# A hybrid decoder layer on eight cores: front seams reordered, the gate projection moved into the scan stage

## The chip, the cores and the metric

One Trainium2 chip; the program runs on eight NeuronCores, each on its own part of the batch, with no traffic between them. Time is device microseconds of the slowest core, the median of the runs. The engines are TensorE (PE, with its weight loads as PEld), VectorE (DVE), ScalarE (ACT), GpSimd (POOL) and SyncE (SP). SP issues most DMAs; POOL issues those that cast f32 weights to bf16 on the way.

## The reference, cut to what matters

```python
h = rms_norm(x, norm1_g) * (1 + scale_m) + shift_m      # modulation from silu(c) @ w_ada
z = h @ w_in                                            # [S5 u | gMLP u | gMLP v | g_a | g_b]
y5, state = s5_scan(s5_u, ...)                          # complex diagonal state space, 32 groups
za  = gelu(y5) @ w_s5_glu + b_s5_glu
y_a = za[..., :D] * sigmoid(za[..., D:])
v   = layer_norm(gelu(gm_v))                            # rows; returned for the samples
s   = causal_mix(w_sp, v) + b_sp                        # 8 heads, 128 x 128 per chunk
y_b = (gelu(gm_u) * s) @ w_gm_out                       # gelu(gm_u) is "the gate" below
merged = sigmoid(g_a) * y_a + sigmoid(g_b) * y_b
x = x + gate_m * (merged @ w_out)                       # then a gated ConvFFN and a last norm
```

## The kernel before, in words

A core holds T = 2176 rows: 2048 prompt rows in 16 tiles of 128 and one tile of 128 sample rows (16 samples of 8). Five stages run one after the other with a barrier between them; inside a stage each engine runs its own list in the order in which it is written, and waits on semaphores. Nothing moves over a barrier unless it was issued ahead of it.

**Front** (`stage_front`). It turns the S5 parameters into the matrices LA, LC and KC, the sine and cosine tables (`table_angle` on DVE, the sine on ACT, then a DMA to `scr_tab`), the modulation (`mod`, L249, `modulation`), and x into the normed, transposed `hT`: `turn(b)` is L291, for four tiles eight groups of four matmuls against a diagonal `dg`, the groups evicted in turn by ACT (L400) and DVE (L603). `proj(b)` (L316) makes the S5 input `uT`. `la_kc(i)` is a pair of L259 and L266. `row(j)` (L326) makes four modulation rows, whose 2 MB of weights each come by POOL's queue into one buffer. A table's store must have landed before DVE writes the next table.

**S5** (`stage_s5`). Eight scans on DVE (n = 0 to 7, L1053 to L1086), each fed by `la(n)` on TensorE (L857) and a table load by SP (L775). After every second scan TensorE computes `y(q)` (L903, L909, eight steps, ACT takes the gelu of each). `mod(j)` (L867) is a modulation row. The banks: scans 0 to 3, y 4 and 5, `mod` 6, transposes 7.

**Mix** (`stage_mix`). A list `SCHED` of steps "gm" 0 to 18 and 40 items. Step n runs on TensorE `mix(n-2)` (L1271), `u_proj(n-1)` (L1280, 32 matmuls, the gate) and `v_proj(n)` (L1287); on ACT `normed(n-1)` (vb), the gate's gelu (gu, L1415) and the gelu of v (vg, L1421); on DVE the norm's statistics, the spatial mix's gain and offset (L1469) and the product with gu (L1477); on POOL one power. Item (m, b) is a 128-column piece of the merge for 512 rows: L1324, L1329, L1334, L1339, L1345. Items 0 to 5 stand behind steps 7, 9, 11, 13, 15 and 17, the others behind step 18. The stage first loads its constants by SP (12 DMAs from L1239 to L1244), and TensorE waits for all of them at L1297.

**Output** (`stage_out`): per tile one output projection (L1608), residual, norm and transpose, with four x buffers; POOL issues the first four pairs of up-projection weights (`load_wu`, L1141) at once. **FFN** (`stage_ffn`) is the convolutional feed-forward part.

Of the kernel before, what the change touches and what calls it, by code (L numbers as in the profile page):

```python
# [7 lines left out]
F32 = mybir.dt.float32  # L8
# [8 lines left out]
NT = 17  # L17
# [36 lines left out]
def stage_front(nc, K):  # L54
    pb, pp, ident, hT, uT = K.pb, K.pp, K.ident, K.hT, K.uT
    with contextlib.ExitStack() as ph:
# [33 lines left out]
        nr = mk("s5nr", [128, 16]); den = mk("s5den", [128, 16]); t16 = mk("s5t16", [128, 16])  # L90
# [41 lines left out]
        rbad = mk("bada_row", [17, 512]); rrow = ktmp[0:17, :, :].rearrange("p a c -> p (a c)")  # L132
# [12 lines left out]
        with nc.Block() as block:  # L145
            @block.sync
            def _(e):
# [4 lines left out]
                e.dma_start(out=dn, in_=K.sd.rearrange("(q g) h -> q (g h)", q=4)).then_inc(s_an, 16)  # L152
                for ri, src in enumerate((K.cre, K.cim)):
                    for v in range(2):
                        e.dma_start(out=Cn[ri][:, :, v, :], in_=src.rearrange("(b g) h p -> (g h) b p", b=4)).then_inc(s_C, 16)
                for ri, src in enumerate((K.bre, K.bim)):
                    e.dma_start(out=Bn[ri], in_=src.rearrange("(pr gi) p h -> pr (gi p h)", gi=2)).then_inc(s_B, 16)
# [8 lines left out]

                def table_out(qq):
# [3 lines left out]
                for t in range(NX, NT):  # L171
                    e.wait_ge(s_tr, 8 * ((t - NX) // 4 + 1))
                    e.dma_start(out=xt[t % NX][:], in_=K.x[t * 128:(t + 1) * 128, :]).then_inc(s_x[t % NX], 16)
                    if t == 11 or t == 15:
                        table_out(t // 4 - 2)
                table_out(2)
                table_out(3)
# [37 lines left out]
            def _(e):  # L215
# [10 lines left out]
                e.wait_ge(s_C, 64)  # L226
                for ri in range(2):
                    for b in range(4):
                        ins = e.transpose(pb[6 + ri][:, b * 128:(b + 1) * 128], Cn[ri][:, b, :, :].rearrange("p a b -> p (a b)"), ident[:])
                ins.then_inc(s_tps, 1)  # L230
                e.wait_ge(s_B, 32)
                for ri in range(2):
                    for h in range(16):
                        ins = e.transpose(pb[1 + ri][:, h * 16:(h + 1) * 16], Bn[ri].rearrange("p (c h) -> p h c", h=16)[:, h, :], ident[0:16, 0:16])
                ins.then_inc(s_Bps, 1)
                e.wait_ge(s_col, 112)
                e.transpose(pb[3][:, 0:24], bgr, ident[0:24, 0:24])
                for k in range(4):
                    e.transpose(pb[3][:, 24 + k * 44:24 + (k + 1) * 44], wcn[:, k, :], ident[0:44, 0:44])
                e.transpose(pb[3][:, 200:216], bgn, ident[0:16, 0:16]).then_inc(s_tps, 1)  # L240
                e.wait_ge(s_cT, 1)

# [9 lines left out]
                def la_kc(i):  # L252
# [15 lines left out]
                    ins.then_inc(s_kps, 1)  # L268
                e.wait_ge(s_acol, 2)
# [33 lines left out]
                def proj(b):  # L303
# [8 lines left out]
                    for q in range(4):  # L312
                        if 4 * b + q >= 2:
                            e.wait_ge(s_ua, 4 * b + q - 1)
                        for k in range(8):
# [3 lines left out]
                def row(j):  # L319
                    e.wait_ge(s_rw, 16 * (j + 1))  # L320
                    if j:
                        e.wait_ge(s_rev, j)
                    else:
                        e.wait_ge(s_la, 8)
                    for k in range(8):
                        ins = e.matmul(pb[4][0:17, :], K.cT[:, k, :], wad[1][:, k, :], start=(k == 0), stop=(k == 7))  # L326
                    ins.then_inc(s_rps, 1)
                turn(0)
# [1865 lines left out]
```

## Time and profile before

| | us |
|---|---|
| median of 3 runs (lowest, highest) | 1246.95 (1246.86, 1265.28) |
| the profiled execution | 1244.29 |
| its span, slowest of 8 cores | 1242.8 |
| spans of the 8 cores | 1224.3 to 1242.8 |
| busy: PE, DVE, ACT, POOL | 1054.0, 764.9, 500.3, 341.0 |

The page says that TensorE is busy 85% of the span. That is a mean over five stages with different limits: the page's slices show 2 to 7 tenths in the first quarter and 9 in the rest. Start us in the rows further down count from the span's start; "[10.35 <- X]" is idle time ahead of an instruction and what ended it.

### The profile page before, as it was taken

The numbers are of one execution on the slowest core, as the hardware profiler recorded it, in microseconds if no ns is written. First come the engines' busy times: TensorE is split into PE (matmuls) and PEld (weight loads), VectorE is DVE, ScalarE is ACT, GpSimd is POOL, SyncE is SP. The second block draws the span as 40 slices with busy tenths as digits, with TensorE's granted clock in tenths as the row PEclk, the third lists the DMA queues.
The fourth block names the chain that finished last, engine by engine and source line by source line (L and its number), as shares of the span: only waits on it lengthen the run. The fifth ranks groups of instructions, "written<-read, shape, count | busy, mean of one in ns | idle before, by whom it ended". The sixth has DMA issues, their size and how long they took to land. (4 is left out here: it accounts for less than half of the span.)

```text
span 1242.8 us, 19046 instructions; the slowest of 8 cores (1224.3 to 1242.8 us)
## 1 busy us (share of the span) xinstructions
PE 1054.0 (85%) x6544; PEld 564.4 (45%) x6544; DVE 764.9 (62%) x1228; ACT 500.3 (40%) x733; POOL 341.0 (27%) x315
## 2 busy tenths in 40 slices
PE   2577574388499999999986889979999999997997
PEld 2566342244266554444443334434444455554443
DVE  5674462889256664555457957757622799997332
ACT  2534531055334444554434544434411455553111
POOL 3000111221300011211020057646422555552222
PEclk9888877577799999999998989999999999999999
DMA  9682436744640024563099669998522777750222
GB/s 188 115 170 69 87 70 133 135 92 100 97 80 2 1 33 54 75 83 47 1 200 278 234 119 127 144 122 83 51 102 102 119 69 69 68 52 14 79 102 102
DMA packets 179499, 120.23 MB, mean 97 GB/s; under 512 B 126404, under 2 KB 163044, under 8 KB 179340
## 3 DMA queue, kind: packets, MB, share of 16 engines
q0 software_dynamic: 148336, 52.47, 39.4%
q1 hardware_dynamic: 31068, 66.53, 16.8%
q8 instruction: 54, 0.88, 0.3%
q14 instruction: 41, 0.34, 0.1%
HBM read 147.28 MB, written 23.61 MB: 138 GB/s over the span
## 5 line engine op out<-in xcount | busy, mean ns | idle before, releaser
L1851 PE MATMUL pp<-hT,gy_region 128*128 128x512 bf16 (+1 forms) x1408 | 309.9, 380 | 10.2 <-DMA gy_region<-w_up 8.6
L1851 PEld LDWEIGHTS pp<-hT,gy_region 128*128 128x128 bf16 x1408 | 136.0, 97 | 175.0 <-issue 14.5
L1863 PE MATMUL pp<-wdn,aT 128*128 128x512 bf16 x748 | 163.5, 382 | 2.2 <-DVEq L2037 2.2
L1755 POOL TENSOR_TENSOR aT<-Cg,Cv 128x1024 bf16<-128x1024 f32 (+1 forms) x44 | 103.4, 2349 | 72.5 <-DVE Cv L1967 40.3
L1863 PEld LDWEIGHTS pp<-wdn,aT 128*128 128x128 bf16 x748 | 73.5, 98 | 91.5 <-issue 4.7
L1767 POOL TENSOR_TENSOR x1t<-x1t,yt 128x512 f32<-128x512 f32 x34 | 43.1, 1266 | 133.0 <-DVE yt L2004 133.0
L1915 ACT ACTIVATE junk<-x1t 128x1024 bf16<-128x1024 f32 x17 | 18.0, 1056 | 148.1 <-POOL x1t L1767 148.1
L1888 ACT ACTIVATE Cv<-pp,bcv,wc 128x1024 f32<-128x1024 f32 (+1 forms) x44 | 52.8, 1199 | 52.0 <-PE pp L1851 51.8
L1141 POOL DMA_DIRECT2D gy_region<-w_up x44 | 41.2, 937 | 110.5 <-POOLq L1210 48.9
L1888 ACT ACTIVATE Cg<-pp,bcv,wc 128x1024 f32<-128x1024 f32 (+1 forms) x44 | 52.9, 1202 | 46.0 <-PE pp L1851 45.8
L1506 DVE SCALAR_TENSOR_TENSOR tB<-tB,tZ 128x512 f32<-128x512 f32 (+1 forms) x40 | 24.4, 611 | 75.6 <-ACT tZ L1392 75.6
L1324 PE MATMUL pp<-hT,wga 128*128 128x512 bf16 (+1 forms) x320 | 66.9, 353 | 2.1 <-DMA wyb<-w_gm_out 2.1
L1339 PE MATMUL pp<-hT,wgb 128*128 128x512 bf16 (+1 forms) x320 | 65.4, 347 | 0.0
L1608 PE MATMUL pp<-wo_gated,mergedT 128*128 128x512 bf16 x256 | 59.7, 389 | 1.6 <-PEq L1210 1.6
L2004 DVE TENSOR_TENSOR yt<-pp,gf_bc 128x512 f32<-128x512 f32 x34 | 23.4, 688 | 56.6 <-PE pp L1863 54.5
L1904 ACT ACTIVATE Cg<-Cg 128x1024 f32<-128x1024 f32 (+1 forms) x44 | 46.1, 1049 | 22.0 <-DVE Cg L1967 20.4
L291 PE MATMUL pp<-dg,xt 128*128 128x128 f32 x256 | 36.4, 311 | 17.3 <-ACT hT L400 10.7
L1958 DVE SCALAR_TENSOR_TENSOR Cg<-pp,wc,Cg 128x1023 f32<-128x1023 f32 x22 | 28.2, 1282 | 35.1 <-ACT Cg L1888 35.1
L1324 PEld LDWEIGHTS pp<-hT,wga 128*128 128x128 bf16 x320 | 29.1, 99 | 33.1 <-issue 3.7
L291 PEld LDWEIGHTS pp<-dg,xt 128*128 128x128 f32 x256 | 35.7, 225 | 18.2 <-issue 17.8
L1388 ACT ACTIVATE tA<-pp 128x512 f32<-128x512 f32 (+1 forms) x40 | 21.3, 533 | 54.2 <-PE pp L1324 54.2
L857 PE MATMUL pp<-uT,LA 32*128 32x272 bf16 x256 | 25.4, 372 | 20.5 <-DVE fin_s L1062 12.8
(330 smaller groups left out, 1892.9 us busy)
## 6 DMA issues: line engine op xcount, KB each, us to landing
gy_region<-w_up POOLq DMA_DIRECT2D x88, 256.0 KB, 6.6
xt<-x SPq DMA_DIRECT2D x17, 512.0 KB, 8.8
xtB<-x SPq DMA_DIRECT2D x17, 512.0 KB, 6.0
x_scratch<-xtB SPq DMA_DIRECT2D x17, 512.0 KB, 6.4
x1t<-x_scratch SPq DMA_DIRECT2D x17, 512.0 KB, 3.4
y<-x1t SPq DMA_DIRECT2D x17, 512.0 KB, 2.6
wad<-w_ada POOLq DMA_DIRECT2D x8, 1024.0 KB, 11.9
wdn<-w_down POOLq DMA_DIRECT2D x8, 704.0 KB, 20.8
```

What stands on the lines that cost most here:

```text
L291: ins = e.matmul(pb[g % 3][:, tt * 128:(tt + 1) * 128], xt[t % NX][:, k * 128:(k + 1) * 128], dg[t % NX][:], start=True, stop=True)
L1141: e.dma_start(out=K.wu[n % K.NW][:, :, 0, :], in_=cw(K.wup[:, i * 128:(i + 1) * 128])).then_inc(K.s_wu[n % K.NW], 16)
L1324: ins = e.matmul(pb[0][:, 0:tn], wga[r][:, k, :], hT[:, k, t0:t0 + tn], start=(k == 0), stop=(k == 7))
L1339: ins = e.matmul(pb[1][:, 0:tn], wgb[r][:, k, :], hT[:, k, t0:t0 + tn], start=(k == 0), stop=(k == 7))
L1608: ins = e.matmul(pb[2 * (t % 2) + h], mergedT[:, k, t * 128:(t + 1) * 128], w[:, k, h * 512:(h + 1) * 512], start=(k == 0), stop=(k == 7))
L1755: e.tensor_tensor(aT[:, i, 0:m], Cg[n % 2][:, 0:m], Cv[n % 2][:, 0:m], ALU.mult).then_inc(s_at, 1)
L1767: e.tensor_tensor(x1t[m % 2][:, sl], x1t[m % 2][:, sl], yt[:, sl], ALU.add).then_inc(s_yr, 1)
L1851: ins = e.matmul(ps[:, c0:c0 + n_], W[:, k, half, :], h2T[:, k, t0 + c0:t0 + c0 + n_], start=(k == 0), stop=(k == 7))
L1863: ins = e.matmul(ps[:, h * 512:(h + 1) * 512], aT[:, kc, loc:loc + 128], wdn[:, kc, h * 512:(h + 1) * 512], start=(kc == 0), stop=(kc == 21))
L1888: e.activation(C[:, 0:m], pp[at[un] % 4][:, halo:halo + m], AF.Identity, bias=bcv[:, c:c + 1], scale=wc[:, c, 2:3]).then_inc(s_tap, 1)
L1904: e.activation(Cg[n % 2][:, 0:m], Cg[n % 2][:, 0:m], AF.Gelu_apprx_tanh).then_inc(s_ge, 1)
L1958: e.scalar_tensor_tensor(C[:, 1:NA], ps[:, 0:NA - 1], wc[:, c, 1:2], C[:, 1:NA], ALU.mult, ALU.add).then_inc(s_t1, 1)
```

## The change

It has five parts.

1. **Front, order.** `mod(0)` and `mod(1)` run before the turned B and C; `mod(2)`, `mod(3)` and `modulation` run after two `la_kc` instead of four; the remaining `la_kc`, `turn`, `proj` and `row` are interleaved anew, and ACT takes the statistics of tiles 8 to 11 ahead of `la(4)` and those of 12 to 15 ahead of `la(6)`; the four tables are made last on DVE and ACT; the x loads no longer stand behind table stores on SP.
2. **S5, the gate.** The 17 tiles' `u_proj` and gelu move here as `gate(t)`, in groups between `y` and `mod`, through bank 6; SP stores each to `scr_gate` (256 KB, f32). `mod` goes to bank 7 and shares it with the transposes. `y(q)` is cut in two around the next `la`. POOL loads the gate's weights first, once the first table and the states have landed.
3. **S5, constants.** The mix's 12 constant DMAs are issued in this stage.
4. **Mix.** `u_proj` and its gelu are gone; SP loads the gate of tile t once the product of tile t-2 is done.
5. **Output.** Seven x buffers instead of four; the sample rows' broadcasts come at tile 6; `load_wu(n)` waits for tile 6 + 2n.

```diff
 # stage_front, TensorE
+                e.wait_ge(s_cT, 1)
+                mod(0)
+                mod(1)
...
                 e.wait_ge(s_acol, 2)
                 e.wait_ge(s_CT, 10)
-                e.wait_ge(s_wc, 4)
-                mod(0)
-                mod(1)
-                for i in range(4):
-                    la_kc(i)
+                la_kc(0)
+                la_kc(1)
                 mod(2)
                 mod(3)
...
                 turn(0)
+                la_kc(2)
+                la_kc(3)
+                turn(1)
+                proj(0)
+                row(0, 0)
                 la_kc(4)
                 la_kc(5)
-                turn(1)
+                turn(2)
+                proj(1)
+                row(1, 1)
                 la_kc(6)
                 la_kc(7)
-                proj(0)
-                turn(2)
-                row(0)
-                proj(1)
                 turn(3)
-                row(1)
                 proj(2)
+                row(2, 2)
                 turn_sample()
-                row(2)
                 proj(3)
                 proj(4)
-                row(3)
+                row(3, 4)
 # stage_front, ACT
+                row(0)
+                stats(range(8, 12))
+                la(4)
+                la(5)
+                evict(2)
+                u_evict(1)
+                row(1)
+                stats(range(12, 16))
+                la(6)
+                la(7)
+                evict(3)
...
+                row(2)
+                table(0)
+                u_evict(3)
+                u_evict(4)
+                table(1)
+                row(3)
+                table(2)
+                table(3)
 # stage_front, DVE
+                evict(3)
+                diag(16)
+                table_angle(0)
+                lc_group(0)
+                sample()
                 table_angle(1)
                 lc_group(1)
-                evict(3)
-                diag(16)
                 table_angle(2)
                 lc_group(2)
 # stage_s5, SP
+                def gate_out(ts_):
+                    for t in ts_:
+                        e.wait_ge(s_gu, t + 1)
+                        e.dma_start(out=K.scr_gu[t], in_=gus[t % 2][:]).then_inc(s_go[t % 2], 16)
                 for n in range(2, 8):
                     e.wait_ge(s_tfree, n - 1)
                     tables(n)
...
+                    gate_out({2: (0, 1), 3: (2, 3, 4), 4: (5, 6), 5: (7, 8), 6: (9, 10), 7: (11, 12)}[n])
 # stage_s5, TensorE
+                def gate(ts_):
+                    for t in ts_:
+                        if t == 0:
+                            e.wait_ge(K.s_wGM, 16)
+                        else:
+                            e.wait_ge(s_gu, t)
+                        for q in range(4):
+                            for k in range(8):
+                                ins = e.matmul(pb[6][:, q * 128:(q + 1) * 128], wGM[:, k, q * 128:(q + 1) * 128], hT[:, k, t * 128:(t + 1) * 128],
+                                               start=(k == 0), stop=(k == 7))
+                        ins.then_inc(s_ups, 1)
                 la(2)
                 past(1)
+                gate(range(3))
+                mod(4)
+                y(0, range(3))
                 la(3)
-                y(0)
+                y(0, range(3, 8))
+                gate(range(3, 6))
                 mod(5)
                 la(4)
                 fin_rows(0)
                 past(2)
+                gate(range(6, 8))
+                y(1, range(3))
                 la(5)
-                y(1)
+                y(1, range(3, 8))
+                gate(range(8, 11))
 # stage_mix, SP
+            gate_in(0)
+            gate_in(1)
...
+            for t in range(2, NT):
+                e.wait_ge(s_yg, t - 1)
+                gate_in(t)
 # stage_mix, TensorE and ACT
-                if 1 <= n <= NT:
-                    u_proj(n - 1)
-                    e.wait_ge(s_ups, t + 1)
-                    e.activation(gu[t % 2][:], pb[5], AF.Gelu_apprx_tanh).then_inc(s_u, 1)
 # stage_out
-        NX = 4
+        NX = 7
                 for n in range(K.NW):
+                    e.wait_ge(s_x1, 2 * (6 + 2 * n) + 2)
                     K.load_wu(e, n)
```

TensorE's list in the front stage, from the second pair of modulation matmuls on, before (L249 `mod`, L291 `turn`, L259 and L266 `la_kc`, L316 `proj`, L326 `row`):

```order
L249 MATMUL pp<-cT,wad 128x17 x64
L291 MATMUL pp<-dg,xt 128x128 x32
L259 MATMUL pp<-ident,gy_region 128x128 x8
L266 MATMUL pp<-CP,gy_region 128x128 x8
L259 MATMUL pp<-ident,gy_region 128x128 x8
L266 MATMUL pp<-CP,gy_region 128x128 x8
L291 MATMUL pp<-dg,xt 128x128 x32
L259 MATMUL pp<-ident,gy_region 128x128 x8
L266 MATMUL pp<-CP,gy_region 128x128 x8
L259 MATMUL pp<-ident,gy_region 128x128 x8
L266 MATMUL pp<-CP,gy_region 128x128 x8
L316 MATMUL pp<-hT,wad 128x512 x32
```

The same place in the changed kernel (L227 `mod`, L284 `turn`, L237 and L244 `la_kc`, L311 `proj`, L318 `row`):

```order
L227 MATMUL pp<-cT,wad 128x17 x64
L284 MATMUL pp<-dg,xt 128x128 x32
L237 MATMUL pp<-ident,gy_region 128x128 x8
L244 MATMUL pp<-CP,gy_region 128x128 x8
L237 MATMUL pp<-ident,gy_region 128x128 x8
L244 MATMUL pp<-CP,gy_region 128x128 x8
L284 MATMUL pp<-dg,xt 128x128 x32
L311 MATMUL pp<-hT,wad 128x512 x32
L318 MATMUL pp<-wad,cT 17x512 x8
L237 MATMUL pp<-ident,gy_region 128x128 x8
L244 MATMUL pp<-CP,gy_region 128x128 x8
L237 MATMUL pp<-ident,gy_region 128x128 x8
```

The pair of `la_kc` ahead of the second turn is an earlier one (it was 4 and 5, it is 2 and 3), and the first projection and row come before the next pair.

TensorE's list in the S5 stage, from the last step of y(0) to the first of y(1), before (L909 and L903 `y`, L867 `mod`, L857 `la`, L887 `fin_rows`, L880 `past`):

```order
L909 MATMUL pp<-HS,LC 32x272 x8
L867 MATMUL pp<-wadB,cT 17x512 x8
L857 MATMUL pp<-uT,LA 128x272 x32
L887 MATMUL pp<-ident,fin_s 32x128 x4
L880 MATMUL pp<-ident,past_rows 128x32 x11
L857 MATMUL pp<-uT,LA 128x272 x32
L903 MATMUL pp<-uT,KC 128x272
```

The same place in the changed kernel (L942 and L936 `y`, L885 `gate`, L898 `mod`, L873 `la`, L920 `fin_rows`, L913 `past`):

```order
L942 MATMUL pp<-HS,LC 32x272 x8
L885 MATMUL pp<-hT,wGM 128x128 x96
L898 MATMUL pp<-wadB,cT 17x512 x8
L873 MATMUL pp<-uT,LA 128x272 x32
L920 MATMUL pp<-ident,fin_s 32x128 x4
L913 MATMUL pp<-ident,past_gy 128x32 x11
L885 MATMUL pp<-hT,wGM 128x128 x64
L936 MATMUL pp<-uT,KC 128x272
```

Three gates stand between y(0) and the `la` that feeds scan 4, and two more ahead of y(1); the `la` of scan 5 stands behind the third step of y(1).

SP's list in the S5 stage, from the load of table 3 to that of table 5, in the changed kernel; before, only the two table loads and one load of past rows stood here:

```order
L772 DMA E<-scr_tab 128x2x512
L797 DMA bsp<-gm_b_sp 64x128 x4
L777 DMA scr_gate<-gate_out_1643 128x512
L777 DMA scr_gate<-gate_out_1644 128x512
L777 DMA scr_gate<-gate_out_1643 128x512
L772 DMA E<-scr_tab 128x2x512
L797 DMA bsp<-gm_b_sp 64x128 x4
L780 DMA past_gy<-scv 32x1408
L777 DMA scr_gate<-gate_out_1644 128x512
L777 DMA scr_gate<-gate_out_1643 128x512
L772 DMA E<-scr_tab 128x2x512
```

The load of table 4 now stands behind the store of gate 4, and that of the past rows behind four more constants.

## Rows read from the trace of the kernel before

**Rows 1.** Stages by window: start:end, length, busy of each engine, clock, DMA share, GB/s

```profile
0.00:205.40 205.40, 121.66 (x844) 95.55 (x846) 116.64 (x234) 81.40 (x138) 26.58 (x30) 0.87 0.56 117
205.40:325.20 119.80, 79.35 (x766) 45.04 (x767) 88.87 (x134) 43.85 (x48) 19.70 (x23) 0.70 0.53 102
325.20:626.30 301.10, 283.29 (x1978) 152.89 (x1979) 161.02 (x340) 133.34 (x226) 43.18 (x62) 0.97 0.34 48
626.30:721.00 94.70, 72.37 (x408) 34.78 (x408) 66.47 (x89) 41.44 (x69) 7.17 (x10) 0.91 0.88 233
```

**Rows 2.** Front stage, TensorE in order of time: start, us, line, tiles, [idle]

```profile
45.72 1.95 PE L266 MATMUL pp<-CP,gy_region 128*128 128x128 f32 x16
65.58 5.57 PE L291 MATMUL pp<-dg,xt 128*128 128x128 f32 x32 [1.68 <-DVE dg L597]
114.05 7.07 PE L316 MATMUL pp<-hT,wad 128*128 128x512 bf16 x32
120.96 7.31 PE L291 MATMUL pp<-dg,xt 128*128 128x128 f32 x64
```

**Rows 3.** Front stage, DVE: the last table and the group behind it

```profile
181.68 2.55 DVE L469 TENSOR_TENSOR E<-F 128x1024 f32<-128x1024 f32 x2 [3.29 <-DMA scr_tab<-E]
189.91 2.90 DVE L576 TENSOR_TENSOR LC<-wvt 64x512 bf16<-64x512 f32 x4
```

**Rows 4.** Front stage, ScalarE rows, and a DMA issue with its us to landing

```profile
106.78 1.04 ACT L380 ACTIVATE junk<-xt 128x1024 bf16<-128x1024 f32 x1
194.48 2.19 ACT L393 ACTIVATE E<-E,nhalf 128x1024 f32<-128x1024 f32 x2
scr_tab<-E SPq DMA_DIRECT2D x8, 512.0 KB, 3.3
```

**Rows 5.** S5 stage, TensorE: the three modulation rows that follow y(0), y(1), y(2)

```profile
265.14 1.89 PE L867 MATMUL pp<-wadB,cT 128*17 128x512 bf16 x8
286.11 1.89 PE L867 MATMUL pp<-wadB,cT 128*17 128x512 bf16 x8
311.66 1.89 PE L867 MATMUL pp<-wadB,cT 128*17 128x512 bf16 x8
```

**Rows 6.** S5 stage, DVE: start of scans 3 and 4

```profile
254.36 1.22 DVE L1053 TENSOR_TENSOR P_pair<-pp,E 128x1024 f32<-128x1024 f32 x1 [0.31 <-DVE fin_p L1086]
269.17 1.22 DVE L1053 TENSOR_TENSOR P_pair<-pp,E 128x1024 f32<-128x1024 f32 x1 [4.64 <-PE pp L857]
```

**Rows 7.** Mix stage, TensorE: the gate projection of one tile at either clock

```profile
342.27 3.57 PE L1280 MATMUL pp<-hT,wGM 128*128 128x128 bf16 x32
359.18 1.95 PE L1280 MATMUL pp<-hT,wGM 128*128 128x128 bf16 x32
```

**Rows 8.** S5 stage, table loads: issue to landing

```profile
DMA to landing us min/median/max: 5.0/6.4/11.8
```

**Rows 9.** Mix stage, TensorE: the wait for constants, and the first spatial mix

```profile
342.11 0.23 PE L1297 MATMUL pp<-ident,lng_rows 4*128 4x4 f32 x1 [10.35 <-DMA lng_bc<-gm_ln_g]
350.49 0.41 PE L1271 MATMUL pp<-WmT,vb 128*64 128x128 bf16 x8
```

**Rows 10.** Mix stage: one step by ScalarE, then one item and pair by TensorE

```profile
363.49 0.59 ACT L1421 ACTIVATE vg<-pp 128x512 f32<-128x512 f32 x1
367.56 0.58 ACT L1415 ACTIVATE gu<-pp 128x512 f32<-128x512 f32 x1
368.04 0.59 ACT L1421 ACTIVATE vg<-pp 128x512 f32<-128x512 f32 x1
...
382.48 0.41 PE L1271 MATMUL pp<-WmT,vb 128*64 128x128 bf16 x8
390.31 1.89 PE L1324 MATMUL pp<-hT,wga 128*128 128x512 bf16 x8
396.45 0.41 PE L1271 MATMUL pp<-WmT,vb 128*64 128x128 bf16 x8
```

**Rows 11.** Output stage, DVE waiting for x: us in total, times, longest

```profile
DVE xtB L1650 <- DMA xtB<-x: 16.1, 3, 10.2
```

More of the change, by code:

```diff
@@ L165, in _ @@
                     e.dma_start(out=xt[t][:], in_=K.x[t * 128:(t + 1) * 128, :]).then_inc(s_x[t], 16)
-                def table_out(qq):
+                for t in range(NX, NT):
+                    e.wait_ge(s_tr, 8 * ((t - NX) // 4 + 1))
+                    e.dma_start(out=xt[t % NX][:], in_=K.x[t * 128:(t + 1) * 128, :]).then_inc(s_x[t % NX], 16)
+                for qq in range(4):
                     for ti in range(2):
@@ L224, in _ @@
                 ins.then_inc(s_tps, 1)
[L226 to L241, printed above, removed]
                 def mod(j):
@@ new lines, in sample @@
+                def sample():
+                    nonlocal n
+                    e.wait_ge(s_v, n)
+                    for h in range(2):
+                        e.wait_ge(s_tr, 33 + h)
+                        gs_ = modT[:, 8 + 4 * h:12 + 4 * h, 1:17].unsqueeze(3).to_broadcast([128, 4, 16, 8])
+                        e.tensor_tensor(smt[h], pb[h].rearrange("p (k n j) -> p k n j", k=4, j=8), gs_, ALU.mult).then_inc(s_smp, 1)
+                    for h in range(2):
+                        e.wait_ge(s_smp, h + 1)
+                        sh_ = modT[:, 4 * h:4 * h + 4, 1:17].unsqueeze(3).to_broadcast([128, 4, 16, 8])
+                        e.tensor_tensor(hT[:, 4 * h:4 * h + 4, 2048:T].rearrange("p k (n j) -> p k n j", j=8), smt[h], sh_, ALU.add).then_inc(s_smp, 1)
@@ L761, in stage_s5 @@
         s_out = K.sem("s_out")
+        gus = [at(nc, "gate_out%d" % i, [128, 512], F32, PRE_AT + 10752 + 2048 * i) for i in range(2)]
+        s_ups, s_gu = K.sem("s_u_psum"), K.sem("s_gate")
+        s_go = [K.sem("s_gate_out_slot%d" % i) for i in range(2)]
         PAST = {1: 0, 2: 1, 4: 2, 6: 3}
@@ L911, in y_outer, with y @@
                     ins.then_inc(s_yps, 1)
-                def y(q):
-                    for j in range(8):
+                def y(q, js):
+                    for j in js:
                         y_inner(q, j)
@@ L943, in _ @@
                 past(3)
+                gate(range(11, 13))
+                y(2, range(3))
                 la(7)
-                y(2)
+                y(2, range(3, 8))
+                gate(range(13, 16))
+                for j in range(6):
+                    y_inner(3, j)
                 mod(7)
                 fin_rows(2)
-                for j in range(6):
-                    y_inner(3, j)
                 e.wait_ge(s_hs0, 4)
@@ L956, in _ @@
                     y_outer(3, j)
+                gate(range(16, 17))
                 fin_rows(3)
@@ L989, in y, with gate @@
                         e.activation(out, pb[y_bank(q, j)][:, 0:NCH], AF.Gelu_apprx_tanh).then_inc(s_y, 1)
+                def gate(ts_):
+                    for t in ts_:
+                        e.wait_ge(s_ups, t + 1)
+                        if t >= 2:
+                            e.wait_ge(s_go[t % 2], 16 * (t // 2))
+                        e.activation(gus[t % 2][:], pb[6], AF.Gelu_apprx_tanh).then_inc(s_gu, 1)
                 turned(sT[:].rearrange("p a r n -> p (a r n)"), pb[7])
                 past(0)
+                past(1)
+                gate(range(3))
                 mod(4)
-                past(1)
                 y(0)
+                gate(range(3, 6))
                 mod(5)
@@ L997, in _ @@
                 past(2)
+                gate(range(6, 8))
                 y(1)
+                gate(range(8, 11))
                 mod(6)
@@ L1001, in _ @@
                 past(3)
+                gate(range(11, 13))
                 y(2)
+                gate(range(13, 16))
                 mod(7)
@@ L1005, in _ @@
                 y(3)
+                gate(range(16, 17))
                 fin_rows(3)
```

298 lines of the change are left out of this document (142 added, 156 removed).

## The prediction, made before the changed kernel was run

> **What bounds the kernel now.** First I cut the span into its five stages by windows and looked at who works in each [rows 1]. Only the mix is full of TensorE (283.3 of 301.1 us). The front (205.4 us) has no engine over 60% and the S5 stage (119.8 us) has DVE at 74% and TensorE at 66% with a granted clock of 0.70: both are chains of hand-overs. In the output stage DVE works 66.5 of 94.7 us and the DMA share is 0.88. The FFN (the last 521.8 us of the 1242.8) is not touched. Then I read each stage in order of time, engine by engine, to see which wait ends last there. In the front the reader is to see how late the first turn comes, at 65.6 us [rows 2], and that the last table with its cosine group only ends at 192.8 [rows 3]. In S5, scans follow each other every 10.2 us with a 0.31 us hand-over, but scan 4 waited 4.64 us for TensorE [rows 6], so TensorE is close behind DVE. In the mix, a step without an item takes 4.55 us on ScalarE and two steps with an item 13.97 us on TensorE [rows 10]. The sum below is made against the profiled execution (1244.3 us); the median is 2.7 us above it, so I add 2.7 at the end.
>
> **Front: 15 us less.** Modulation matmuls 2 and 3 move ahead of two `la_kc`; the second `la_kc` ended at 47.7 and the first turn began at 65.6 [rows 2]. With 1.8 for the matmuls moved ahead and DVE's short operations behind them the turn begins near 49.9. From there to the last prompt tile's eviction TensorE has four turns of 7.3 us, six `la_kc` of 3 us and about 1 us of hand-over each, two projections of 7.1 [rows 2] and two rows of 1.9: 29.2 + 24 + 14.2 + 3.8 = 71.2. One turn at half clock, as the first was (32 matmuls in 5.6 us), adds 3.8. ScalarE now takes four sums of squares (1.04 us each [rows 4], near 1.5 with what follows) ahead of `la(4)` and of `la(6)`: 2 x 6 = 12 that TensorE waits. So the last eviction is at 49.9 + 87 = 136.9. Then comes a new tail, since all four tables stand behind it on DVE. A table and its group take 11.1 us (181.7 to 192.8) [rows 3]. Each next table waits for the sine, 2.2, and the store, 3.3, of the one before [rows 4]: 2.3 + 11.1 + 4.2, then 3 x 11.3 = 51.5. That gives 188.4, and the barrier's 2.5 gives 190.9 against 205.4: 14.5, say 15. The bounds are 5 (every turn slow) and 28 (no wait for statistics, DVE's own sum alone).
>
> **S5: 25 us more.** The 17 gates are 32 matmuls each, 1.8 us at full clock (2.4 GHz) or 3.6 at half (1.2 GHz) [rows 7]. They pass through one bank, so gate t + 1 waits for the gelu of gate t, 0.58 us [rows 10] and two hand-overs, together 0.83 (an estimate from the 0.31 of [rows 6]). Five gates per two scans, in groups of three and two, cost 5 x 1.8 + 3 x 0.83 = 11.5 us. Before, the distance from the end of y(0) to that of y(1) was 21.0 us [rows 5], nearly two scans. TensorE has almost nothing to give in it, since `la`, y, `mod` and the turned rows are serial with ScalarE's gelus. So I take TensorE as the bound: 32.5 us per two scans. The gate's weights are asked for later than the first table, which no longer shares the queues with them; scans 0 and 1 come some 6 us earlier, the first three gates fill the wait for the third `la`, and y(0) ends at 259 instead of 265.1. Then y(1) ends at 291.5 and y(2) at 324. The old tail from there to the stage's end was 325.2 - 311.7 = 13.5 [rows 1, 5]; gates 13 to 15 add 7.0, and gate 16 with its gelu 2.4. SP issues four constants ahead of the past rows that TensorE needs before gate 6: 3 more. The stage ends at 350, 25 later. Bounds: 0 if the gates hid entirely, and 50 at half clock (below).
>
> **Mix: 29 us less.** TensorE no longer waits 10.35 us for the constants; the first spatial mix was at 350.5 [rows 9]. With the slow gate projection (3.6) gone too, and the masks on DVE now ending last, I place it at 338.3: 12.2. Removing the gate does not give 1.8 us a step. In a step without an item ScalarE's loop (gelu of v, statistics on DVE, the power on POOL, shift, normed v) is the bound, and only the gate's place in it goes, 368.04 - 367.56 = 0.48 us [rows 10]. Steps 3 to 7 give 5 x 0.48, and 1.8 once where item 0 follows: 4.2. A pair with an item (6.14 us from 390.31 to 396.45) was TensorE's, 13.97. TensorE alone would now need 10.4, one item plus one loop of 4.07 makes 10.2, and DVE must finish the item's merge before the shift, so I take 11.3: 5 x 2.67 = 13.4. The sample tile's path gives back 0.6. Sum 29.2; bounds 20 and 41 (17 x 1.8 + 10.35). The gate's loads, 256 KB each, are issued two steps (8.1 us) ahead of their use; a table load of twice the size landed in 6.4 us at the median [rows 8]. Without that cover each would cost up to 3 us.
>
> **Output: 13 us less.** DVE waited 16.1 us in three waits for x [rows 11]; the longest, 10.2, comes when the fourth buffer's load sits behind eight weight loads. Seven buffers and weights that start at tile 6 remove it. Some 3 of the 16.1 lie beside TensorE's first projections and give nothing. The same bytes still pass; at a share of 0.88 [rows 1] a few us may return. Bounds 8 and 15.
>
> Sum: 1244.3 - 15 + 25 - 29 - 13 = 1212.3, and 2.7 for the median: **1215**.
>
> **The rule weighed.** Rows show the same 32 matmuls at 3.57 and 1.95 us [rows 7], the slow ones behind 10.35 us of idle time [rows 9]. The Trainium skill, "TensorE: Matmul & The Clock Gate", Part 1 (the HAM clock gate), says that the default state is throttled and activity releases the throttle. By that rule gates put into idle time also speed up their neighbours; this is what rival A builds on.
>
> **The rivals.** A, the gates hide: S5 has 40 us in which TensorE is idle, its clock is 0.70 [rows 1], and 17 x 1.8 = 31 us would fit. If y, `la` and `mod` run at full clock, two scans stay at 21 and the stage at 120: 1215 - 25 = 1190. Against it: scan 4 already waited for TensorE. B, S5 stays at half clock: a gate costs 3.6, and `la` and y more; about 15 us more per two scans, 50 over the stage. Half of that gives 1240, no difference that counts. C, the front's gain is eaten by its tail (tables one after another behind ScalarE's rows): 1215 + 15 = 1230. D, the other side: SP's table loads stand behind stores of gates, so each of six scans waits for issue to landing, 5.0, 6.4 or 11.8 us [rows 8]. At 6.4 this is 38, 1253; at 11.8, 71, 1286. It decides where a load is issued later than its `la` ends; as I place them, each is issued 5 us before that, so it holds only if loads are at their slowest.
>
> **How the numbers follow.** About 2% is what a measurement of this kernel can tell from no change, so faster means under 1222. My forecast has 0.58 (its own range 1203 to 1227, of which 0.50 under 1222), A 0.17, B 0.09, C 0.09, D 0.07. Faster: 0.50 + 0.17 = 0.67. Within 2%: 0.08 + 0.09 + 0.09 = 0.26. Slower: 0.07. The range 1188 to 1240 takes in A, C and half of B, and leaves out D and the rest of B and A.
>
> **What would show it.** In the changed profile: the first turn near 50 and the S5 stage starting near 191; in S5, y ends 32 us apart with DVE waiting for `la` on TensorE (right) or 21 apart (A), a clock under 0.75 (B), or DVE waiting for the table's DMA (D); in the mix no wait at the constants, steps of 4.1 us and pairs of 11.3; in the output stage no wait of 10 us. The forecast is wrong if S5 does not grow, or if a step of the mix loses 1.8 us.

## The result, and the profile after

| | before | after |
|---|---|---|
| median of 5 runs, us | 1246.95 | 1234.12 |
| ratio (95% interval) | | 0.990 (0.9871 to 0.993) |
| the profiled execution, us | 1244.29 | 1233.4 |
| its span, slowest core | 1242.8 | 1231.9 |
| spans of the 8 cores | 1224.3 to 1242.8 | 1212.6 to 1231.9 |

The change makes the kernel 1.0% faster. The prediction said 2.6%. Some executions of every kernel run at a lower clock on one die and take some per cent longer; the ratios leave them out, the medians of the first row do not. These are the stages by window of the kernel after, as in [rows 1], with the same columns (the FFN is the last row):

```profile
0.00:193.90 193.90, 116.45 (x844) 90.71 (x846) 116.88 (x234) 77.19 (x134) 25.43 (x30) 0.88 0.58 124
193.90:347.90 154.00, 109.23 (x1310) 79.03 (x1311) 85.41 (x134) 53.10 (x65) 19.27 (x23) 0.80 0.54 117
347.90:627.50 279.60, 259.31 (x1433) 124.42 (x1434) 159.26 (x340) 123.57 (x209) 43.14 (x62) 0.96 0.41 63
627.50:711.40 83.90, 69.89 (x408) 33.86 (x408) 66.17 (x89) 41.23 (x69) 7.18 (x9) 0.95 0.98 263
711.40:1231.90 520.50, 498.99 (x2552) 236.62 (x2552) 332.18 (x431) 199.30 (x253) 244.20 (x193) 0.98 0.64 91
```

Three stages got shorter by 11.5, 21.5 and 10.8 us, and S5 got 34.2 us longer. TensorE's busy time in S5 rose by 29.9 us and fell in the mix by 24.0, so the work moved as planned; the stage lengths did not follow it one for one.

The cores of one run differ by 19 us, so a stage of one core is a rough measure. For the comparisons below I took each stage on all eight cores, from its first TensorE row to that of the next stage, and then the median of the eight. The ratio beside it is that of the runs to the runs of the kernel before on the same chip; differences of ratios are turned into microseconds by the 1247 us of the kernel before.

| kernel | front | S5 | mix | output | FFN | ratio (95%) |
|---|---|---|---|---|---|---|
| before | 203.3 | 117.7 | 298.5 | 94.9 | 518.7 | 1 |
| after | 195.3 | 149.5 | 276.7 | 82.5 | 519.4 | 0.990 (0.987 to 0.993) |
| after_again | 195.1 | 148.7 | 276.1 | 82.7 | 519.2 | 0.991 (0.987 to 0.994) |
| front_only | 194.8 | 118.4 | 300.9 | 94.8 | 518.4 | 0.994 (0.993 to 0.996) |
| out_only | 203.7 | 117.5 | 299.6 | 81.8 | 516.8 | 0.991 (0.989 to 0.993) |
| late_constants | 195.6 | 109.4 | 302.4 | 83.8 | 521.3 | 0.980 (0.977 to 0.982) |
| no_gate_move | 194.3 | 109.3 | 292.7 | 82.7 | 518.5 | 0.969 (0.967 to 0.971) |
| gates_left_out | 196.2 | 108.8 | 278.7 | 84.3 | 520.5 | 0.962 (0.959 to 0.964) |
| gate_half_work | 197.2 | 135.5 | 279.7 | 84.3 | 520.7 | 0.984 (0.982 to 0.987) |
| gate_two_banks | 196.7 | 142.8 | 278.4 | 82.2 | 518.8 | 0.989 (0.986 to 0.991) |
| sync_order | 197.1 | 142.0 | 277.9 | 83.2 | 520.7 | 0.988 (0.984 to 0.992) |
| stats_first | 194.0 | 148.1 | 317.0 | 82.0 | 519.4 | 1.021 (1.019 to 1.024) |
| gates_in_front | 203.5 | 109.2 | 281.3 | 82.4 | 519.0 | 0.970 (0.967 to 0.973) |
| gates_in_tail | 196.9 | 109.4 | 277.7 | 82.1 | 520.0 | 0.957 (0.954 to 0.960) |

Stages whose code is the same in several kernels show how well such a median repeats: the new front lies between 194.0 and 197.2, S5 with the change's gates between 148.1 and 149.5 (after, after_again, stats_first), S5 without gates between 108.8 and 109.4, the mix without the gate's work between 276.1 and 279.7.

**Front.** TensorE in order of time, against [rows 2]:

```profile
51.19 1.00 PE L227 MATMUL pp<-cT,wad 128*128 128x17 bf16 x32 [2.18 <-DMA wad<-w_ada]
53.84 9.10 PE L284 MATMUL pp<-dg,xt 128*128 128x128 f32 x64 [1.65 <-DVE dg L585]
94.25 1.37 PE L237 MATMUL pp<-ident,gy_region 128*128 128x128 f32 x8 [4.62 <-ACT LA L382]
133.13 8.11 PE L284 MATMUL pp<-dg,xt 128*128 128x128 f32 x64 [1.41 <-DVE dg L585]
193.86 3.81 PE L873 MATMUL pp<-uT,LA 32*128 32x272 bf16 x32 [24.75 <-PEq L46]
```

The first turn begins at 53.8 instead of 65.6. The wait for a weight (2.18) and the two of ScalarE's squares (4.62 and one more of 4.95) are all there. The last row is the one to remember: TensorE idles 24.75 us at the end of the front, behind DVE's tables (23.1 to 25.4 us on the eight cores).

**S5.** TensorE in order of time:

```profile
226.96 3.59 PE L885 MATMUL pp<-hT,wGM 128*128 128x128 bf16 x32
231.39 3.56 PE L885 MATMUL pp<-hT,wGM 128*128 128x128 bf16 x32 [0.84 <-ACT gate_out L1038]
235.79 1.95 PE L885 MATMUL pp<-hT,wGM 128*128 128x128 bf16 x32 [0.84 <-ACT gate_out L1038]
237.66 1.90 PE L898 MATMUL pp<-wadB,cT 128*17 128x512 bf16 x8
259.01 1.90 PE L898 MATMUL pp<-wadB,cT 128*17 128x512 bf16 x8
...
267.07 1.35 PE L913 MATMUL pp<-ident,past_gy 32*128 32x32 f32 x11 [3.66 <-DMA past_gy<-scv]
```

L885 is a gate, L898 a modulation row. The first two gates run at 1.2 GHz and take 3.6 us where the third takes 1.95. Then there is a hand-over of 0.84 us to ScalarE and back ahead of each further gate of a group, and 3.66 us of waiting for past rows that SP issued behind constants. What DVE waits for in S5, the longest groups (us in total, times, longest):

```profile
DVE P_pair L1109 <- PE pp L873: 28.5, 4, 9.6
DVE P_pair L1109 <- DMA E<-scr_tab: 12.6, 2, 8.2
```

Before the change the first of these was 4.6 us in one wait [rows 6]. Now four of the eight scans wait for `la` on TensorE. The table wait of 8.2 us (scan 5) is rival D's mechanism on one scan; y(2), which needs that scan, did not wait for it. At the end of the stage SP and TensorE show this:

```profile
307.17 34.41 SPq L777 DMA_DIRECT2D scr_gate<-gate_out  x6
341.67 0.38 SPq L807 DMA_DIRECT2D s_re<-st_mod_rows  x1
345.80 0.41 SPq L811 DMA_DIRECT2D p_im<-fin_p_rows  x1
```

```profile
341.90 0.27 PE L1003 MATMUL pp<-ident,fin_p 128*32 128x128 f32 x1 [1.02 <-ACT st_mod_rows L1020]
347.87 0.59 PE L1342 MATMUL pp<-wGM,hT 128*128 128x512 bf16 x1 [5.71 <-PEq L768]
```

SP holds the state stores behind the last gates' stores and issues ten of them in a row from 341.7 on; the barrier is 5.71 us wide where it was 2.87 before:

```profile
325.20 3.56 PE L1287 MATMUL pp<-wGM,hT 128*128 128x512 bf16 x8 [2.87 <-PEq L771]
```

**Mix.** TensorE: the first spatial mix, and two pairs with an item:

```profile
361.82 0.64 PE L1334 MATMUL pp<-WmT,vb 128*64 128x128 bf16 x8
...
397.37 0.41 PE L1334 MATMUL pp<-WmT,vb 128*64 128x128 bf16 x8 [0.82 <-DVE stmp L1515]
408.68 0.41 PE L1334 MATMUL pp<-WmT,vb 128*64 128x128 bf16 x8 [0.82 <-DVE stmp L1515]
420.33 0.41 PE L1334 MATMUL pp<-WmT,vb 128*64 128x128 bf16 x8 [1.17 <-DVE stmp L1515]
```

The first spatial mix comes 13.9 us into the stage (25.3 before), and a pair takes 11.3 us (once 11.7; 13.97 before). A step without an item, on DVE:

```profile
378.45 0.16 DVE L1501 SCALAR_TENSOR_TENSOR nmr<-mv,rstd 128x1 f32<-128x1 f32 x1 [0.99 <-POOL rstd L1290]
378.62 1.12 DVE L1515 SCALAR_TENSOR_TENSOR stmp<-pp,lng_col,mix_offset 128x128 f32<-128x128 f32 x4
379.92 0.69 DVE L1523 TENSOR_TENSOR ygT<-stmp,gu 128x512 bf16<-128x512 f32 x1 [0.17 <-DVE stmp L1515]
380.53 0.69 DVE L1487 BATCH_NORM_STATS2 st<-vg 128x6 f32<-128x512 f32 x1
381.39 0.18 DVE L1492 BATCH_NORM_AGGREGATE mv<-st 128x2 f32<-128x6 f32 x1 [0.17 <-DVE st L1487]
381.68 0.15 DVE L1495 TENSOR_SCALAR mv<-mv 128x1 f32<-128x1 f32 x1
382.82 0.16 DVE L1501 SCALAR_TENSOR_TENSOR nmr<-mv,rstd 128x1 f32<-128x1 f32 x1 [0.99 <-POOL rstd L1290]
```

The step is 4.37 us (382.82 - 378.45), and DVE is in all of it, with only its own hand-overs and POOL's power between. In the kernel before, the same DVE rows made a step of 4.55 us, and the statistics began 0.10 us after ScalarE's vg [rows 10] had ended:

```profile
368.73 0.69 DVE L1441 BATCH_NORM_STATS2 st<-vg 128x6 f32<-128x512 f32 x1
```

So the gate's gelu, which stood ahead of vg, held this chain up by 0.18 us a step and no more.

**Output.** The counterpart of [rows 11]: 7.0 us in two waits for x instead of 16.1 in three.

```profile
DVE xtB L1697 <- DMA xtB<-x: 7.0, 2, 5.0
```

### The profile page after: what moved, and what is told of

It reads as the page before. It is cut to its first block and busy times, and to the rows that moved or that the text cites. A ratio compares the mean times of both kernels' runs of the same rounds, so it can differ in the third digit from the quotient of the medians.

```text
span 1231.9 us, 19121 instructions; the slowest of 8 cores (1212.6 to 1231.9 us)
## 1 busy us (share of the span) xinstructions
PE 1053.9 (86%) x6544; PEld 564.6 (46%) x6544; DVE 759.9 (62%) x1228; ACT 494.4 (40%) x729; POOL 339.2 (28%) x315
## 5 line engine op out<-in xcount | busy, mean ns | idle before, releaser
L1898 PEld LDWEIGHTS pp<-hT,gy_region 128*128 128x128 bf16 x1408 | 136.6, 98 | 172.1 <-issue 12.5
L1655 PE MATMUL pp<-wo_gated,mergedT 128*128 128x512 bf16 x256 | 57.5, 379 | 1.6 <-PEq L1272 1.6
L873 PE MATMUL pp<-uT,LA 32*128 32x272 bf16 x256 | 22.3, 339 | 35.9 <-PEq L46 24.8
L885 PE MATMUL pp<-hT,wGM 128*128 128x128 bf16 x544 | 39.6, 240 | 8.8 <-ACT gate_out L1038 8.8
L1342 PE MATMUL pp<-wGM,hT 128*128 128x512 bf16 x136 | 38.8, 437 | 6.0 <-PEq L768 5.7
L1393 PEld LDWEIGHTS pp<-hT,wgb 128*128 128x128 bf16 x320 | 29.0, 98 | 30.2
```

What stands on the lines that cost most here:

```text
L885: ins = e.matmul(pb[6][:, q * 128:(q + 1) * 128], wGM[:, k, q * 128:(q + 1) * 128], hT[:, k, t * 128:(t + 1) * 128], start=(k == 0), stop= ...
L1393: ins = e.matmul(pb[1][:, 0:tn], wgb[r][:, k, :], hT[:, k, t0:t0 + tn], start=(k == 0), stop=(k == 7))
L1655: ins = e.matmul(pb[2 * (t % 2) + h], mergedT[:, k, t * 128:(t + 1) * 128], w[:, k, h * 512:(h + 1) * 512], start=(k == 0), stop=(k == 7))
L1898: ins = e.matmul(ps[:, c0:c0 + n_], W[:, k, half, :], h2T[:, k, t0 + c0:t0 + c0 + n_], start=(k == 0), stop=(k == 7))
```

## The experiments

### One part alone: front_only, out_only

The kernel before, with the whole of the new `stage_front`, or the whole of the new `stage_out`, in place of the old; nothing else.

> The kernel before with the front stage of the change alone. By the two traces the S5 stage should start 11 to 12 us earlier and nothing else change: 1247 - 11.5 = 1235.5. By my forecast 15 earlier: 1232. A rival: the front's gain is given back in S5, whose first scans wait for tables and past rows by DMA: 1244 or more.

Measured: 0.994, so 7.2 us. The front falls by 8.5 at the median core, but S5 grows by 0.7 and the mix by 2.4. The part is worth half of the 15 that I gave it.

> The kernel before with the output stage of the change alone (seven buffers, weights from tile 6 on, late sample constants). By the two traces the stage falls from 94.7 to about 84: 1247 - 11 = 1236; by my forecast 1234. A rival: the FFN's first weights come later and give part back: 1240 or more.

Measured: 0.991, 11.1 us; the stage falls by 13.1. The term of 13 was right: 13.1 by the stage, 11.1 by the ratio.

### The gate move undone: no_gate_move

```diff
 # S5: gate() on TensorE and ScalarE, gate_out() on SP, and their waits
-                gate(range(3))
...
-                gate(range(16, 17))
 # mix, TensorE, and the gelu on ScalarE as in the kernel before
-            gate_in(0)
-            gate_in(1)
+                if 1 <= n <= NT:
+                    u_proj(n - 1)
```

> The changed kernel with the gate projection and its gelu put back into the mix (no scratch, no loads); new front, early constants and new output stage stay. Theory 1 (the move costs its whole length in S5, since TensorE is serial there): S5 falls from 154.0 to about 107 (17 gates of 1.95 us, some at 3.6, and 11 hand-overs of 0.87 go), the mix rises from 279.7 to about 293 (five pairs of 13.97 instead of 11.3): 1234 - 47 + 14 = about 1200, faster than both. Theory 2 (my forecast's sizes: 22 in S5 against 22 in the mix): within 5 us of the changed kernel, 1230 to 1238.

Measured: 0.969, 1205.8 us. It is 2.1% faster than the whole change (0.969 against 0.990). So the gate's move, for which the scratch was made, costs 26 us net, and the other four parts bring 39. By stage, the move adds 40.2 us to S5 (109.3 to 149.5) and takes 16.0 from the mix (292.7 to 276.7). Theory 1 said 47 and 14; the theory of 22 against 22 is out. In this kernel every scan from the second to the eighth starts 0.31 us after the one before ends:

```profile
DVE P_pair L1068 <- DVE fin_p L1101: 2.2, 7, 0.3
```

No scan waits for TensorE. Without gates S5 is DVE's stage; with them it is TensorE's.

### The two prices apart: gates_left_out

```diff
 # S5 of no_gate_move, mix of the change
-                e.dma_start(out=gu[t % 2][:], in_=K.scr_gu[t]).then_inc(s_u[t % 2], 16)
+                e.dma_start(out=gu[t % 2][:], in_=K.x[t * 128:(t + 1) * 128, 0:512]).then_inc(s_u[t % 2], 16)
```

> No gate is computed anywhere: S5 as in no_gate_move, the mix as in the changed kernel, whose 17 loads of 256 KB read rows of x in place of the scratch (so the gate's projection and gelu are left out of the computation). It parts the move's two prices. Theory (the gates' whole length lands on S5): against no_gate_move the mix alone gets 16 us shorter, 1206 - 16 = 1190, and the changed kernel stands 43 above this one, all in S5. Rival (the loads cost the mix): 1198 or more, and the rest of the 28 us by which no_gate_move beats the changed kernel lies in the mix.

Measured: 0.962. The mix is 14.0 us shorter than that of no_gate_move and 2 us longer than that of the change, with the same loads. The change's S5 is 40.7 us longer than this one. So the whole price lies in S5, and the mix's gain of 14 to 16 stands with the loads in it. What the loads cost by themselves is not shown: DVE waited for one once, 1.0 us on the profiled core of the change and 5.3 on that of this run. In the total only 0.7% (9 us) of the mix's 14 are seen against no_gate_move; the two ran on different chips, and here the front, the output stage and the FFN stood 5.5 us higher in sum. By the total alone (0.962, or 1199 us) the rival, 1198 or more, would have been right; the stages decide against it.

### What the 40 us consist of: gate_half_work, gate_two_banks, sync_order

```diff
 # gate_half_work
-                            for k in range(8):
+                            for k in range(4):
 # gate_two_banks: GB = [6, 7, 6, 6, 7, 6, 6, 7, 6, 7, 6, 6, 7, 6, 7, 6, 6]
-                        e.activation(gus[t % 2][:], pb[6], AF.Gelu_apprx_tanh).then_inc(s_gu, 1)
+                        e.activation(gus[t % 2][:], pb[GB[t]], AF.Gelu_apprx_tanh).then_inc(s_gu, 1)
 # sync_order: past_in(b) ahead of the row constants, and
-                gate_out(range(13, 17))
                 for q in range(4):
+                    if q == 2:
+                        gate_out(range(13, 16))
+                    if q == 3:
+                        gate_out(range(16, 17))
```

> The changed kernel with half of each gate's matmuls in S5 (16 instead of 32; the gate's sum is left half done), gelu, stores and loads as they are. If TensorE's time is what the gates cost: 17 x 0.98 at full clock and some 4 us at half clock go, 18 to 20 us, time 1214. If hand-overs, gelus or the sync queue carry most of the price: 8 or less, 1225 to 1233.

> The changed kernel with the gates in S5 alternating between two PSUM banks, so that the next gate's matmuls need not wait for the gelu of the one before. 10 of the 11 hand-overs of 0.87 us inside the groups go. If TensorE's order sets S5: 154.0 falls by 7 to 9 and the time to about 1226. If scans or DMA set it: no change, 1233 to 1235.

> The changed kernel with two things moved on the sync engine's queue in S5: the past rows ahead of the four row constants that stand before them, and the first state rows' stores ahead of the gates 13 to 16. TensorE's wait of 3.66 us for the past rows goes and the barrier behind S5 falls from 5.7 to 2.8: 1234 - 6.5 = 1227.5. Rival: the scans or the DMAs behind take the place: 1232 or more.

Measured in S5, against 149.5 (148.7 on the repeat): 135.5, 142.8 and 142.0. So half of the matmuls are worth 14.0 (18 to 20 were expected), the hand-overs 6.7 (7 to 9), and SP's order 7.5 (6.5). TensorE's order sets the stage: halving the gates took 13.0 us of its busy time in S5 (106.0 to 93.0 at the median core) and 14.0 from the stage.

Twice 14.0 and the other two make 42, near the 40 of the move. The sum is rough: it takes the second half of the matmuls to be worth what the first is, and the parts act on each other (with two banks, TensorE's second wait for past rows was 7.98 us on the profiled core, 3.66 in the change). The trace gives nearly the same sum another way. At the median core the 17 gates keep TensorE busy for 38.7 us, but the rest of its work in S5 takes 67.3 us where it takes 78.9 in no_gate_move, since the granted clock of the stage is 0.80 to 0.83 over the cores instead of 0.70 to 0.73. That leaves 27 for the matmuls.

In sync_order both waits for past rows are shorter on the profiled core (1.05 and 1.99 where they were 4.75 and 3.66), and the barrier is 2.96 where it was 5.71:

```profile
339.71 3.57 PE L1345 MATMUL pp<-wGM,hT 128*128 128x512 bf16 x8 [2.96 <-PEq L768]
```

The total did not follow to the full: by the ratios it fell by 7, 2 and 3 us. In all three profiled executions the front, which the edit does not touch, and the mix stood 1 to 3 us higher than in the change. From end to end the intervals of the two ratios leave room for 14, 8 and 12 us, so the totals neither bear out nor refute the stage's figures; by themselves they lie at the rivals' numbers. That TensorE sets S5 rests on the length of the stage, not on these totals.

### The early constants alone: late_constants

```diff
 # no_gate_move, with the twelve constant loads back at the head of SP's list in the mix
-                e.dma_start(out=K.wsp_n[:], in_=K.wsp.rearrange("h t s -> t h s")).then_inc(K.s_gc, 16)
```

> no_gate_move with the twelve constants loaded at the start of the mix, as before the change. My forecast of 10.35 us of wait: 1216. By the stages of front_only against no_gate_move (mix 300.9 against 292.7, S5 118.4 against 109.3) the constants are worth 8 and the new order in S5 the other 9: 1214. A rival, that S5 is shorter because of something the constants do: 1206 to 1209.

Measured: 0.980, 1.1% (13 us) above no_gate_move. The mix is 9.7 us longer, the S5 stage is the same 109.4. So the constants are worth 9.7 us by the stage, close to the 10.35 of wait that I read in [rows 9]; the rival, that they make S5 shorter, is out. The wait itself is longer here and only in part seen in the mix:

```profile
323.56 1.94 PE L1306 MATMUL pp<-ident,wsp_n 128*128 128x128 f32 x8 [14.94 <-DMA lng_bc<-gm_ln_g]
```

The new order inside S5 (the first past rows earlier, y(q) cut around `la`, the table before the gate's weights) is worth 9.0 by itself (118.4 in front_only, 109.4 here). The three were not tried one by one, but the past rows show in the traces: TensorE waited 11.6 to 14.8 us for the second load of them on the cores of front_only, and at most 1.1 us here. In the kernel before:

```profile
249.18 1.03 PE L880 MATMUL pp<-ident,past_rows 32*128 32x32 f32 x8 [11.77 <-DMA past_rows<-scv]
```

### Is DVE's chain the bound of a step: stats_first

```diff
-                if n >= 2:
-                    mixed(n - 2)
                 if n < NT:
                     stats(n)
+                if n >= 2:
+                    mixed(n - 2)
```

> The changed kernel with one order changed on DVE in each step of the mix: the statistics of tile n ahead of the merge of tile n - 2. The steps ahead of item 0 took 4.37 us, which is DVE's own chain (shift, four merges, product, statistics, and POOL's power behind them), not ScalarE's loop of 4.07 that my forecast took. If that chain is the bound, the steps fall to 3.9 to 4.1 and the mix by 2 to 4 us: 1231. If TensorE at half clock or the gate's loads set the steps: nothing, 1234.

Measured: 1.021, 39 us slower than the change, where I expected 3 faster. TensorE, and then DVE:

```profile
374.84 0.64 PE L1334 MATMUL pp<-WmT,vb 128*64 128x128 bf16 x8 [3.45 <-DVE stmp L1515]
375.41 3.59 PE L1342 MATMUL pp<-wGM,hT 128*128 128x512 bf16 x8
382.45 0.64 PE L1334 MATMUL pp<-WmT,vb 128*64 128x128 bf16 x8 [3.45 <-DVE stmp L1515]
```

```profile
379.85 0.69 DVE L1487 BATCH_NORM_STATS2 st<-vg 128x6 f32<-128x512 f32 x1 [4.23 <-ACT vg L1467]
```

A step became 7.61 us. I had counted DVE's work and not what stands behind it on the others. TensorE runs `mix(n-2)` ahead of `v_proj(n)`, and `mix(n-2)` needs the bank that DVE's merge of tile n - 3 frees. With the statistics of n - 1 ahead of that merge, DVE waits for ScalarE's vg(n - 1), that for `v_proj(n - 1)`, and only then is the bank freed for the next mix: all four engines in one ring, 0.64 + 3.59 on TensorE, 0.60 on ScalarE, 1.02 and 1.13 on DVE, and the hand-overs. In the steps shown TensorE, idle for 3.45 us of each, ran `mix` and `v_proj` at 1.2 GHz (0.64 and 3.59 us, where 0.41 and 1.89 are seen at 2.4 GHz). The run neither shows nor refutes that DVE's chain alone bounds the old order; that rests on the seven rows above.

### Gates where TensorE is idle: gates_in_front, gates_in_tail

If gates are dear in S5 because TensorE is the bound there, they should be free in the 24.75 idle microseconds at the end of the front. Both kernels start from no_gate_move. The gates of the tiles beside items are computed behind the last projection, evicted as plain copies (ScalarE then makes sines), and get their gelu in the mix after loading.

```diff
 # gates_in_tail, stage_front
+GF = list(range(7, 17))
 # POOL, after row weights 2: into two x buffers that are free by then
+                        for h in range(2):
+                            e.dma_start(out=wG[h], in_=cw(K.win[h * 512:(h + 1) * 512, 512:1024])).then_inc(s_fw, 16)
 # TensorE, after proj(4), ahead of row(3)
+                for i, t in enumerate(GF):
...
+                            ins = e.matmul(pb[7 - i % 2][:, q * 128:(q + 1) * 128], wG[k // 4][:, k % 4, q * 128:(q + 1) * 128], hT[:, k, t * 128:(t + 1) * 128],
 # ScalarE: one copy, table(1), five copies, table(2), four copies, row(3), table(3)
```

> no_gate_move with eight of the gate projections (tiles 8 to 15, those beside items in the mix) computed in the 24.75 us at the end of the front in which TensorE is idle behind DVE's tables, evicted as plain copies, stored by the gpsimd queue, loaded in the mix and passed through the gelu there. If gates are free where TensorE idles and nothing waits for it: the front stays near 194, the mix loses 1.8 + 3 x 2.67 + 1.8 = 11.6, time 0.9689 - 0.009 = 0.960 of the kernel before (1197). If the gate's weights (asked for at 161) or the copies hold up the tables, the front grows by 3 to 6 and the time stays at 0.965 to 0.97.

Measured: 0.970. The mix fell by 11.4 (292.7 to 281.3), as forecast (11.6), but the front grew by 9.2 where 3 to 6 were the worst that I had named. TensorE shows why:

```profile
178.44 14.73 PE L360 MATMUL pp<-hT,wad 128*128 128x128 bf16 x224 [4.50 <-DMA wad<-w_in]
195.34 2.60 PE L360 MATMUL pp<-hT,wad 128*128 128x128 bf16 x32 [2.18 <-ACT xt L472]
204.88 3.81 PE L895 MATMUL pp<-uT,LA 32*128 32x272 bf16 x32 [6.93 <-PEq L46]
```

The weights could only be asked for when the projection's were done with, landed at 178.4, and the last gate ended at 197.9.

> gates_in_front with its one fault mended: there the gate's weights were asked for at 161 and landed at 178, and the front ended at 203.5 in place of 194. Here they are asked for at 118, into two buffers of x that are free by then, so that ten gates (tiles 7 to 16) can start behind the last projection, near 162, and end near 183, ahead of the last modulation row. If gates cost nothing where TensorE is idle and no chain waits for it: front 194 to 196, S5 109, mix 292.7 - 13 = 280, time 0.959 to 0.962 of the kernel before. If ScalarE's ten copies or the row behind the gates hold up the tables: front 198 to 202 and 0.965.

Measured: 0.957 (0.954 to 0.960), 1197.0 us: faster than the kernel before by 4.3% and than the change by 3.3%.

```profile
165.35 5.18 PE L360 MATMUL pp<-hT,xt 128*128 128x128 bf16 x90 [0.50 <-ACT uT L425]
171.18 13.02 PE L360 MATMUL pp<-hT,xt 128*128 128x128 bf16 x230 [0.65 <-issue]
185.23 1.89 PE L332 MATMUL pp<-wad,cT 128*17 128x512 bf16 x8 [1.04 <-ACT xt L472]
196.96 3.81 PE L897 MATMUL pp<-uT,LA 32*128 32x272 bf16 x32 [9.84 <-PEq L46]
```

Ten gates fill 165.4 to 184.2, and TensorE still idles 9.84 us behind the tables. The front is 2.6 us longer than in no_gate_move, which is inside the 194.0 to 197.2 over which the same front spreads, S5 is the same, and the mix 15.0 shorter. Ten gates moved bring nearly as much in the mix as the 17 of the change (16.0): the seven of the first steps, which DVE's chain bounds, bring next to nothing there.

### The change once more: after_again

> The changed kernel once more, beside the others on their chip, so that stages of stats_first and gates_in_front can be compared with it on one chip: ratio 0.990 again, 0.987 to 0.993.

Measured: 0.991 (0.987 to 0.994), and every stage within 0.8 us of the first profile at the median core.

## Why the prediction was right or wrong

Forecast terms against the stages at the median core:

| term | forecast | measured |
|---|---|---|
| front | -15 | -8.0 |
| S5 | +25 | +31.8 |
| mix | -29 | -21.8 |
| output | -13 | -12.4 |
| FFN | 0 | +0.7 |
| sum | -32 | -9.7 (runs: -12.5, interval 9 to 16) |

The time of 1234 lies in the range (1188 to 1240), yet the forecast of 1215 was wrong: three of four terms missed by 7 us, and all in the same direction. The steps that failed are that the first gates fill a wait in S5, that ScalarE's loop bounds a step of the mix without an item, and the size of the front's term.

**S5, the mechanism right, the term mis-sized.** The paragraph said that TensorE is nearly the bound and that a gate costs its whole length; DVE's 28.5 us of waiting for `la` show it. The forecast's 259, 291.5 and 324 for the ends of the y's are counted as though the stage still began at 205.4. Counted from the stage's own start, y(0) ended at 57.5 (forecast 53.6), y(1) 37.8 later (32.5), y(2) 31.8 later (32.5), and the tail was 26.9 (26). The step that failed is "the first three gates fill the wait for the third `la`". They filled nothing. In TensorE's list they stand behind that `la` and behind the past rows, so neither the wait ahead of the `la` (6.33 us) nor the one for the past rows (4.75) could hold them; and from there on y(0) had all it needed. So the three gates (3.59, 3.56, 1.95 and two hand-overs, 10.8 us) stood on the path, two of them at 1.2 GHz. In no_gate_move y(0) ends 46.8 into its stage, 10.7 earlier. The 5.3 us more up to y(1) are the wait of 3.66 for past rows, whose 3 I had put into the tail, and one more gate at 3.59; the tail has 2.8 of a wider barrier instead. Two terms were too small. The new order inside S5 is worth 9.0, of which I had credited 6. SP's queue costs 7.5 (past rows and the state stores behind the gates), of which I had counted 3. A gate was put at 1.8 us where [rows 7] shows 1.95, 2.6 us over 17. In sum the gates' price was put at 31 (25 + 6) and is 40.

**Mix, two steps.** The 12.2 for the start of the stage held but for 0.9: it is 11.3, and late_constants puts the constants at 9.7 against 10.35. "5 x 2.67" for the pairs held: the five of them, the last with the sample tile, gave back 12.3 us where 12.8 were counted. What failed is "In a step without an item ScalarE's loop (...) is the bound". The forecast took 0.48 us off each such step. With the gelu gone the bound was DVE's chain of 4.37, so at most 0.18 was to be had, and even that was lost: from the first spatial mix to the seventh it is 32.5 us (32.0 before), with one wait of 1.04 for a gate's load and a slow `v_proj` ahead of item 0, which took 1.5 of the 1.8 counted there. That is 4.7 of the missing 7.

```profile
380.25 1.89 PE L1342 MATMUL pp<-wGM,hT 128*128 128x512 bf16 x8
384.40 0.41 PE L1334 MATMUL pp<-WmT,vb 128*64 128x128 bf16 x8 [2.26 <-DVE stmp L1515]
384.74 3.38 PE L1342 MATMUL pp<-wGM,hT 128*128 128x512 bf16 x8
```

A further 1.7 went behind the last mix, where the wait for an item's weights grew from 2.05 to 3.59.

**Front, an over-sized term.** On the profiled core the first turn was 3.9 us later than forecast (a weight's DMA took 2.18 of it), the turns took 35.1 where I had 33.0, and the stage ended 3.0 late. The rest is which cores are compared: I subtracted from core 6, whose front took 205.3, while the fronts of four cores took 200.4 to 201.3 and the median was 203.3 (2 us), and the profiled core of the change stands 1.4 below its median.

**Output.** Right within 1 us at the median core (12.4), 10.8 on the profiled ones; the wait of 10 us is gone.

**The rivals.** A (gates hide) is refuted by no_gate_move. One part of it held: the neighbours of the gates did get faster, 67.3 us of other TensorE work in S5 against 78.9. B's mechanism (half clock) was there for a few gates only, four of 17 on the profiled core; S5's granted clock rose from 0.70 to 0.80. The emptied steps of the mix show `v_proj` at 3.37 and 1.89 us by turns where it was 1.89 throughout. The Trainium skill, "TensorE: Matmul & The Clock Gate", Part 1, has the throttled state as the default that activity releases. The trace agrees in both directions: S5 with more work got the higher clock, the mix with less got slow matmuls. C's outcome, 1230, is nearest to the result, but not by its mechanism: the front's tail did not eat its gain. D's table wait came once among the six scans that it names (8.2 us, scan 5), off the path.

What the prediction did not do is price the gate's move by itself. Its own numbers held the answer: 31 in S5 against some 19 in the mix is a loss of 12, where 24 by the stages were measured; it was covered by the gains of four unrelated parts.

## What to carry to other kernels

Price each part of a bundle by itself, sum and sign: here four parts brought 39 us and the fifth, the one with all the machinery, gave 26 back. Work moved off a full engine is only worth what that engine's chain gives up step by step (here nothing in steps that another engine bounds), and where it lands it costs its length and its hand-overs, less what its neighbours gain by a higher clock (here 38.7 us of gates, 11.6 given back), unless the target stretch shows that engine idle behind another one and nothing waiting for it. Take baselines from the median of all cores, and look for the long idle row at a barrier first: 24.75 us of it held ten gates for at most 2.6.

## What was not expected of the hardware

The eight cores run the same program on equal sizes and differ: in the kernel before, the fronts of cores 0, 2, 4 and 6 took 205.3 to 205.8 us and those of the other four 200.4 to 201.3. In out_only, which has the same front, there were two such groups of four again (199.6 to 201.9 and 205.4 to 206.6), the long ones now on cores 1, 2, 4 and 6. In the change, with its new front, they were gone (192.2 to 198.3). The cause was not tried.
